# Attention outputs turned by transposing transfers instead of TensorE, and the first gate tile's transfers in another order

**Trace summary.** One profiled execution on the slowest core, in us unless ns is written; L12 is line 12 of the kernel. 1 busy time (PEld: TensorE's weight loads), 2 busy tenths in 40 slices (PEclk: granted clock), 3 DMA queues, 4 the chain that ended last, 5 costly groups with the idle time before them and its releaser, 6 DMA issues.

```text
span 2937.5 us, 64851 instructions; the slowest of 8 cores (2902.4 to 2937.5 us)
## 1 busy us (share of the span) xinstructions
PE 2840.2 (97%) x19274; PEld 1608.3 (55%) x19274; DVE 1660.8 (57%) x3433; ACT 1384.4 (47%) x2588; POOL 411.0 (14%) x529
## 2 busy tenths in 40 slices
PE   5999999999999999999899999999999999899997
PEld 2444444446666666666565665666666555444443
DVE  5745443526777667777886676576584244333333
ACT  3433211016777677777665655555566300133333
POOL 0000000000000110001121111112111133122222
PEclk9999999999999999999999999999999999999999
DMA  7575553544423642435355465466456676844342
GB/s 206 175 189 153 121 119 97 131 103 109 93 53 87 119 81 66 92 89 94 76 125 121 107 137 124 105 135 139 106 130 131 199 220 199 246 127 109 113 108 88
DMA packets 243808, 368.83 MB, mean 126 GB/s; under 512 B 70896, under 2 KB 192880, under 8 KB 235376
## 3 DMA queue, kind: packets, MB, share of 16 engines
q1 hardware_dynamic: 185680, 255.62, 29.7%
q0 software_dynamic: 26432, 94.29, 19.7%
q10 hardware_dynamic: 31360, 14.68, 1.8%
HBM read 381.08 MB, written 97.12 MB: 163 GB/s over the span
## 4 chain that ended last, share of the span: by engine, by line
PE 87%; DMA 5%; DVE 4%; issue 2%; ACT 1%; DVEq 0%; SPq 0%; ACTq 0%; POOLq 0%
PE ps L1333 34%; PE ps L1330 15%; PE ps L1380 10%; PE ps L1358 9%; PE ps L1429 6%; PE ps L1462 6%; PE ps L1438 5%; DMA arena<-MK_s 2%; DVE arena L1737 1%; DVE arena L1723 1%; DMA arena<-GT_s 1%; PE ps L1472 1%; DMA arena<-arena 1%; DMA arena<-w_main 0%; PE ps L1447 0%
## 5 line engine op out<-in xcount | busy, mean ns | idle before, releaser
L1333 PE MATMUL ps<-arena 128*128 128x384 bf16 (+1 forms) x6400 | 1420.2, 346 | 7.9 <-DVE arena L1781 3.6
L1333 PEld LDWEIGHTS ps<-arena 128*128 128x128 bf16 x6400 | 623.2, 98 | 415.4 <-issue 20.0
L1595 ACT ACTIVATE arena<-arena 128x384 bf16<-128x384 f32 (+3 forms) x880 | 533.2, 620 | 226.6 <-DVE arena L1827 194.2
L1380 PEld LDWEIGHTS ps<-arena 128*128 128x128 bf16 x5408 | 442.5, 98 | 319.0 <-issue 48.0
L1380 PE MATMUL ps<-arena 128*128 128x129 bf16 x5408 | 597.0, 221 | 19.4 <-DVE arena L1847 14.0
L1599 ACT ACTIVATE arena<-ps 128x384 bf16<-128x384 f32 (+3 forms) x880 | 438.2, 498 | 333.4 <-PE ps L1358 331.6
L1358 PE MATMUL ps<-arena 128*128 128x384 bf16 (+3 forms) x1760 | 582.1, 331 | 6.0 <-DVE arena L1827 5.8
L1827 DVE TENSOR_TENSOR arena<-ps,arena 128x384 f32<-128x384 f32 (+3 forms) x880 | 490.0, 566 | 164.2 <-PE ps L1358 154.2
L1330 PE MATMUL ps<-arena 128*128 128x512 bf16 x2048 | 494.1, 382 | 10.0 <-DVE arena L1737 5.1
L1847 DVE TENSOR_TENSOR arena<-arena 128x384 bf16<-128x384 bf16 (+2 forms) x832 | 341.1, 424 | 209.5 <-ACT arena L1599 191.3
L1330 PEld LDWEIGHTS ps<-arena 128*128 128x128 bf16 x2048 | 200.8, 98 | 213.9 <-issue 22.8
(11 more groups left out here) (112 smaller groups left out, 1694.7 us busy)
## 6 DMA issues: line engine op xcount, KB each, us to landing
arena<-w_main POOLq DMA_DIRECT2D x96, 512.0 KB, 6.0
arena<-MK_s SPq DMA_DIRECT2D x80, 384.0 KB, 5.4
arena<-V_s SPq DMA_DIRECT2D x16, 1032.0 KB, 5.7
arena<-w_v POOLq DMA_DIRECT2D x32, 512.0 KB, 10.1
arena<-x_T SPq DMA_DIRECT2D x16, 1024.0 KB, 8.8
arena<-SG_s SPq DMA_DIRECT2D x16, 832.0 KB, 7.0
arena<-x_tok SPq DMA_DIRECT2D x13, 1024.0 KB, 5.7
arena<-x_T SPq DMA_DIRECT2D x16, 768.0 KB, 6.8
```

The lines of the kernel that those rows point to most:

```text
L1333: ins = e.matmul(pk[:, 0:w], lhsT=B.wk[P.wk[gk, a] % 3][:, c, :], rhs=B.hT[t][:, c, :], start=(c == 0), stop=(c == NCH - 1))
L1380: ins = e.matmul(ps[b][:, col:col + 129], lhsT=B.PT[n % 6][:, j * 128:(j + 1) * 128], rhs=B.V[par][:, kt, :], start=(kt == 0 and j == j0), ...
L1595: e.activation(out=B.PT[n % 6][:, c_lo:w], in_=B.Sp[n % 3][:, c_lo:w], func=AF.Exp, bias=B.ccol[:, i, kt:kt + 1], scale=1.0).then_inc(a_P, 1)
```

**Old kernel.**

- Time, median of 3 runs: 2944.14 us (2940.56 to 2948.09)
- The profiled execution: its time, its span: 2939.3 us, 2937.5 us
- Spans of even cores 0, 2, 4, 6: 2906.8, 2907.2, 2905.2, 2902.4 us
- Spans of odd cores 1, 3, 5, 7: 2933.2, 2937.5, 2933.2, 2923.9 us
- Granted TensorE clock, mean of a core: 0.991 to 0.994
- Busy on core 3: PE, DVE, ACT, POOL: 97%, 57%, 47%, 14%
- Chain that ended last: PE, DMA, DVE, issue: 87%, 5%, 4%, 2%

**Computes.**

```python
def reference(x, p, positions, g_norm, w_in, b_f, w_branch_a, w_branch_b, w_out,
              g_ple, w_ple_gate, w_ple_up, g_final):
    B, S, _ = x.shape                       # 4, 4096; D_MODEL 2048
    for i in range(DEPTH):                  # DEPTH = 1
        h = rmsnorm(x, g_norm[i])
        proj = h @ w_in[i]
        qa, ka, va, za, qb, kb, vb, fb, zb, ga, gb = jnp.split(proj, SPLIT_POINTS, axis=-1)
        ...
        oa = moba_attention(qa, ka, va).transpose(0, 2, 1, 3).reshape(B, S, WA)   # 8 heads of 128
        ya = (oa * jax.nn.silu(za)) @ w_branch_a[i]
        ...
        ob = fox_attention(qb, kb, vb, logf).transpose(0, 2, 1, 3).reshape(B, S, WB)  # 8 heads of 128
        yb = (ob * jax.nn.silu(zb)) @ w_branch_b[i]

        mixed = jax.nn.sigmoid(ga) * ya + jax.nn.sigmoid(gb) * yb
        x = x + mixed @ w_out[i]

        pg = jax.nn.sigmoid(rmsnorm(x, g_ple[i]) @ w_ple_gate[i])
        x = x + (p[i] @ w_ple_up[i]) * pg
    return rmsnorm(x, g_final)
```

**Patch.** Right after a tile's output is divided, SyncE starts a transposing transfer of `On` into `GT` (new item D). Ten steps after the tile's end, instead of two, VectorE multiplies `GT` by `ZS` in place (item T), and the store follows. TensorE has no part in it any more, and no bank is used for it. Some buffers lie 16 bytes further on. At the end, the first two output tiles take their last two chunks from the mix buffers in SBUF instead of through `MT_s`; the gate weights are asked for in other places among SyncE's transfers; and the last transposition of `h2` is issued ahead of two output stores instead of behind one of them.

```diff
                     add(("O", o))
+                    add(("D", o))
...
-                    turn_due.append((n + 2, o))
+                    turn_due.append((n + 10, o))
...
     def turn_tile(self, o):
-        self.open_slot(("T", o))
-        self.close_slot(("T", o), "v_gt", o + 1)
         self.items.append(("T", o))
...
# SyncE
+            elif kind == "D":
+                o = it[1]
+                n = TILES[P.qtiles[o][1]][1]
+                e.wait_ge(v_On, P.oend[o])
+                if o >= 2:
+                    e.wait_ge(d_gt[o % 2], 16 * (o // 2))
+                e.dma_start_transpose(out=B.GT[o % 2][:, 0:128 * n].rearrange("p (j q) -> p j q", q=128),
+                                      in_=B.On[o % 2][:, 0:n, :].rearrange("p j d -> p (j d)")).then_inc(d_ot[o % 2], 16)
...
         e.dma_start(out=mxt[0][:, 0:14, :], in_=MT_s[0][:, 0:14, :]).then_inc(d_mx0, 16)
+        def gate_weights(b):
+            e.dma_start(out=PGr[:, :, b * 512:(b + 1) * 512],
+                        in_=PG_s[:, :, b * 512:(b + 1) * 512].rearrange("c p t -> p c t")).then_inc(d_pg[b], 16)
         e.wait_ge(pe_ya, units)
+        gate_weights(0)
+        e.dma_start(out=upr, in_=UP_s.rearrange("c p t -> p c t")).then_inc(d_tail, 16)
         e.dma_start(out=gple, in_=g_ple).then_inc(d_gple, 16)
         e.wait_ge(v_ta, units)
         e.wait_ge(p_mix, units // 2)
+        e.dma_start(out=mxt[1][:, 0:14, :], in_=MT_s[1][:, 0:14, :]).then_inc(d_mxt[1], 16)
         stores_done(e, d_mts, 16)
-        e.dma_start(out=mxt[0][:, 14:16, :], in_=MT_s[0][:, 14:16, :]).then_inc(d_mxt[0], 16)
         tokens(1)
-        mixed(1)
-        for b in range(4):
-            e.dma_start(out=PGr[:, :, b * 512:(b + 1) * 512], ...).then_inc(d_pg[b], 16)
-            if b == 0:
-                e.dma_start(out=upr, in_=UP_s.rearrange("c p t -> p c t")).then_inc(d_tail, 16)
+        gate_weights(1)
+        mixed(2)
         tokens(2)
+        e.wait_ge(d_h2T, 16)
+        gate_weights(2)
+        gate_weights(3)
+        e.wait_ge(pe_o, 8)
         e.dma_start(out=gfin, in_=g_fin).then_inc(d_gfin, 16)
-        mixed(2)
         for t in range(no):
             if t + 3 < no:
                 mixed(t + 3)
-            if t + 1 < no:
+            if t + 1 < no - 1:
                 e.wait_ge(d_h2T, 16 * (t + 1))
                 e.wait_ge(v_h2, t + 2)
...
+            if t == no - 3:
+                e.wait_ge(d_h2T, 16 * (no - 1))
+                e.wait_ge(v_h2, no)
+                e.dma_start_transpose(out=mxt[no % 2], in_=h2).then_inc(d_h2T, 16)
             e.wait_ge(v_y, t + 1)
...
# TensorE
-            elif kind == "T":
-                ...
-                e.wait_ge(v_On, P.oend[o])
-                for j in range(TILES[P.qtiles[o][1]][1]):
-                    ins = e.transpose(out=pk[:].bitcast(BF16)[:, j * 128:(j + 1) * 128], in_=B.On[o % 2][:, j, :],
-                                      identity=identb[:])
-                ins.then_inc(pe_g, 1)
...
         def first_out_tile():
             for c in range(NCH):
                 if c == 14:
-                    e.wait_ge(d_mxt[0], 16)
+                    e.wait_ge(p_mix, units // 2)
+                rows = mxt[0][:, c, :] if c < 14 else mix[c % 2][:, 0:128]
...
-        e.wait_ge(v_ta, units)
+        e.wait_ge(v_ta, units - 4)
...
# VectorE, item O
                 if o >= 2:
-                    e.wait_ge(pe_g, P.done["T", o - 2])
+                    e.wait_ge(d_ot[o % 2], 16 * (o // 2))
...
# VectorE, item T
                 e.wait_ge(v_z, P.zcount["Z", i, t, 0])
-                if o >= 2:
-                    e.wait_ge(d_gt[o % 2], 16 * (o // 2))
-                e.wait_ge(pe_g, s)
-                e.tensor_tensor(out=B.GT[o % 2][:, 0:w], in0=ps[P.bank[it]][:].bitcast(BF16)[:, 0:w],
+                e.wait_ge(d_ot[o % 2], 16 * (o // 2 + 1))
+                e.tensor_tensor(out=B.GT[o % 2][:, 0:w], in0=B.GT[o % 2][:, 0:w],
                                 in1=B.ZS[i % 2][:, q:q + w], op=ALU.mult).then_inc(v_gt, 1)
```

More of the change, by code:

```diff
@@ L137, in memory @@
             m["SQ"] = at + 32768
-            at = put(at, [("KT1", nk * 256), ("V1", nk * 258 + 2), ("Q1", q), ("ZS1", q), ("CROW", 6144), ("P", 6144),
+            at = put(at, [("KT1", nk * 256), ("V1", nk * 258 + 18), ("Q1", q), ("ZS1", q), ("CROW", 6144), ("P", 6144),
                           ("SP", 6144), ("ON", 2048), ("GT", 2048), ("MASK", 8192), ("TAB", 8192)])
@@ L141, in memory @@
             m["RT"] = m["TAB"]
-            assert m["SQ"] + 12288 <= at <= 155728, at
-            put(155728, [("WK", 12288), ("TZ", 4096), ("SG", 2048), ("WV", 16384), ("VST", 8256), ("T12", 4096),
+            assert m["SQ"] + 12288 <= at <= 155744, at
+            put(155744, [("WK", 12288), ("TZ", 4096), ("SG", 2048), ("WV", 16384), ("VST", 8256), ("T12", 4096),
                          ("SEL", 2432), ("FLOG", 1024), ("CCOL", 1024)])
@@ L157, in memory @@
             put(131072, [("WV", 16384), ("VST", 8256)])
-            put(155728, [("WK", 12288), ("XST", 32768), ("KST", 2048)])
+            put(155744, [("WK", 12288), ("XST", 32768), ("KST", 2048)])
             put(m["XST"], [("T12", 4096), ("RT", no * 1024), ("MASK", 12288)])
@@ L813, in build_program @@
     ri = sb("ri", [128, 2], F32)
-    ARENA = 207440
+    ARENA = 207456
     arena = sb("arena", [128, ARENA // 4], F32)
@@ L854, in build_program @@
     d_gt = [sem("d_gt%d" % i) for i in range(2)]
+    d_ot = [sem("d_ot%d" % i) for i in range(2)]
     d_sg = [sem("d_sg%d" % i) for i in range(3)]
@@ L934, in build_program @@
     PGr = bf_at(77824, 32768).rearrange("p (c t) -> p c t", t=D)
[L935 to L938, removed]
+    wabr = [bf_at(155744 + 4096 * i, 2048).rearrange("p (c t) -> p c t", t=128) for i in range(3)]
+    mix = [bf_at(168032 + 4864 * i, 2432) for i in range(2)]
+    sgl = [bf_at(177760 + 9728 * i, 4864).rearrange("p (w t) -> p w t", t=2432) for i in range(2)]
+    xt = [f32_at(a, 2048) for a in (197216, 174080, 182272)]
     upr = bf_at(143360, 4096).rearrange("p (c t) -> p c t", t=D)
@@ L945, in build_program @@
     sig = [bf_at(194560 + 1024 * i, 512) for i in range(2)]
-    junk2 = bf_at(205392, 512)
-    junk3 = bf_at(206416, 512)
+    junk2 = bf_at(205408, 512)
+    junk3 = bf_at(206432, 512)
     class Buffers:
@@ L1229, in sync_program @@
         e.wait_ge(p_mix, units // 2)
+        e.dma_start(out=mxt[1][:, 0:14, :], in_=MT_s[1][:, 0:14, :]).then_inc(d_mxt[1], 16)
         stores_done(e, d_mts, 16)
-        e.dma_start(out=mxt[0][:, 14:16, :], in_=MT_s[0][:, 14:16, :]).then_inc(d_mxt[0], 16)
         tokens(1)
-        mixed(1)
-        for b in range(4):
-            e.dma_start(out=PGr[:, :, b * 512:(b + 1) * 512],
-                        in_=PG_s[:, :, b * 512:(b + 1) * 512].rearrange("c p t -> p c t")).then_inc(d_pg[b], 16)
-            if b == 0:
-                e.dma_start(out=upr, in_=UP_s.rearrange("c p t -> p c t")).then_inc(d_tail, 16)
+        gate_weights(1)
+        mixed(2)
         tokens(2)
+        e.wait_ge(d_h2T, 16)
+        gate_weights(2)
+        gate_weights(3)
+        e.wait_ge(pe_o, 8)
         e.dma_start(out=gfin, in_=g_fin).then_inc(d_gfin, 16)
-        mixed(2)
         for t in range(no):
@@ L1244, in sync_program @@
                 mixed(t + 3)
-            if t + 1 < no:
+            if t + 1 < no - 1:
                 e.wait_ge(d_h2T, 16 * (t + 1))
                 e.wait_ge(v_h2, t + 2)
[L1248 to L1253, removed]
+                e.wait_ge(pe_pg, 8 * (t + 1))
+                e.dma_start_transpose(out=h2T, in_=h2).then_inc(d_h2T, 16)
+            if t == no - 3:
+                e.wait_ge(d_h2T, 16 * (no - 1))
+                e.wait_ge(v_h2, no)
+                e.dma_start_transpose(out=mxt[no % 2], in_=h2).then_inc(d_h2T, 16)
             e.wait_ge(v_y, t + 1)
@@ L1406, in tensor_program @@
                 pk = bank(it)
+                if i == 8:
+                    e.wait_ge(d_constb, 16 * 2)
                 e.wait_ge(v_sel, 2 * (i - 7))
@@ L1437, in out_tile @@
                 for c in range(NCH):
-                    ins = e.matmul(ps[b][:], lhsT=mxt[t % 2][:, c, :], rhs=WOr[:, c, b * 512:(b + 1) * 512],
+                    rows = mix[c % 2][:, 128:256] if t == 1 and c >= 14 else mxt[t % 2][:, c, :]
+                    ins = e.matmul(ps[b][:], lhsT=rows, rhs=WOr[:, c, b * 512:(b + 1) * 512],
                                    start=(c == 0), stop=(c == NCH - 1))
@@ L1444, in first_out_tile @@
                 if c == 14:
-                    e.wait_ge(d_mxt[0], 16)
+                    e.wait_ge(p_mix, units // 2)
+                rows = mxt[0][:, c, :] if c < 14 else mix[c % 2][:, 0:128]
                 for b in range(4):
-                    ins = e.matmul(ps[b][:], lhsT=mxt[0][:, c, :], rhs=WOr[:, c, b * 512:(b + 1) * 512],
+                    ins = e.matmul(ps[b][:], lhsT=rows, rhs=WOr[:, c, b * 512:(b + 1) * 512],
```

(11 more changed lines are left out.)

**After the run.** Change in run time: +3.7%.

| | before | after |
|---|---|---|
| Time, median | 2945.23 us (4 runs) | 3055.47 us (4 runs, 3047.69 to 3422.97) |
| Ratio | | 1.0366, 95% interval 1.0331 to 1.0402 |
| Profiled execution: its time, its span | 2939.3, 2937.5 us | 3054.02, 3052.3 us |
| Spans of the even cores | 2902.4 to 2907.2 us | 2877.5 to 2881.5 us |
| Spans of the odd cores | 2923.9 to 2937.5 us | 3045.2 to 3052.3 us |

The highest run of after, 3422.97 us, had a lower clock on all cores and is not in the ratio. The kernel became 3.7% slower. The even cores became 26.5 us faster; the odd ones, which set the time, about 118 us slower (means of four).

A forecast was written before the change was run, and what follows sets the result against it. The prediction took TensorE to bound the kernel, with the odd cores setting the time. Its terms, 11 + 4 - 3 + 5 - 2.5 + 2 = 16.5 us, gave about 2927 us from 2944 us, range 2911 to 2943 us.

The forecast's parts named there:

- 11 us for the 208 turning matmuls of an odd core: Attention stage, odd cores: 208 TensorE matmuls of 128 columns, at 0.054 us each, fall away, giving 11 us.
- the further 4 us for idle time around these matmuls: Attention stage: TensorE stood 6.3 us idle before the turning matmuls; 4 us of it was counted as gain.
- counted with 16 us: Attention stage: an even core loses 304 turning matmuls, about 16 us, so it stays ahead of the odd cores.
- Most should be in time: Attention stage: 64 transposing transfers have about 9 us each before VectorE reads them; new waits cost 3 us.
- The way to a slower kernel that the prediction named: Attention stage: small transfers take 13.6 us under load, VectorE stands before each product; about 2990 us; slower: chance 0.11.
- a gain of 4.5 us: Final stage: 5 us from a faster transposing transfer, minus 2.5 us for gate weights, plus 2 us from two small terms.
- late gate weights: Final stage: weight blocks 2 and 3 (4 MB) are asked for only as the transposing transfer lands; 2 to 3 us lost.
- With weights kept back the transfer should take about 8.1 us: Final stage: the transposing transfer before the first gate tile falls from 13.61 us to about 8.1 us, giving 5 us.
- the last two terms: Final stage: the shortcut for the last two chunks gives 1 us, the earlier last transposition 1 us.

**Why the prediction was wrong.**

**Main cause.** The kernel became 3.7% slower because the transposing transfer of each head's last tile goes out on the odd cores in the same microsecond as GpSimd's weight casts (in 15 of 16 heads). These last transfers take 16.6 us in the median (up to 21.3 us), those of the other tiles 2.4 to 3.3 us. VectorE came to the product of such a tile, ten steps behind its end, 7.4 to 9.7 us after the transfer was issued. So it stood 8 us per head, 138 us in all, and TensorE lost 100 us of it (its waits for VectorE's sums and masks went from 19.8 us on the slowest core before to 119.9 us on the slowest core after). Moving only the time of the product, to 20 steps for these 16 tiles, brought the kernel to 2938.5 us. Moving only the casts, held back to a head's 27th step, brought it to a ratio of 0.9993 to before (0.9955 to 1.003). Moving only the next head's keys left it at 3050.7 us.

**11 us for the 208 turning matmuls of an odd core: not measured alone, but not contradicted; the net gain of their stage was 4 to 11 us.** With the product of the last tiles at 20 steps, the windows of the odd cores lasted 1652.1 us instead of 1663.1 us in the mean of one execution each, 11.1 us less. This is a net figure, with old and new waits in it, and the further 4 us for idle time around these matmuls cannot be seen in it. With the casts held back the same stage lasted 1658.8 us, 4.3 us less. The even cores, counted with 16 us, gained 26.5 us over the whole. Before, the VectorE of even core 0 had stood 106 us before products of turned tiles, that of odd core 3 27 us; that this is why the even cores gained more was not tried.

**"Most should be in time", 3 us of new waits: this step failed.** The prediction gave a transfer 9 us and took 8.1 us, the median of transfers of 512 KB in the final stage, as more than these small ones would need. The 9 us was about right (7.4 to 9.7 us), the median of the small ones was 4.1 us, and 47 of 64 products waited for nothing. But VectorE's new waits came to 138 us instead of 3 us. A median of the final stage was carried over to a place with other traffic. The profile before had the warning, in the loads of a head's keys and of its values (size, median us to landing):

```profile
arena<-KT_s SPq DMA_DIRECT2D x16, 608.0 KB, 16.2
arena<-V_s SPq DMA_DIRECT2D x16, 1032.0 KB, 5.7
```

The keys were asked for just when the casts went out (on core 5 before, at 876.5 and 874.8 us in one head), and moved away from the casts in the changed kernel they landed in 5.2 us. Nothing on an engine waited for them in the profile before, so the delay was free; the change put a transfer with a reader some nine microseconds behind it in the same place. The even cores, whose step takes about 1.9 us, had twice the time for a transfer: on core 0 the longest took 21.0 us, but VectorE waited only twice, 10.7 us in all.

**The way to a slower kernel that the prediction named, with a chance of 0.11 for a slower kernel, was the right one, with a wrong price.** It said that transfers of 13.6 us would make VectorE stand, and took 1 us of TensorE for each of 64 tiles, 2990 us. It was the last tile of each head with 8 us, and a further cost that this price had not: the granted clock. TensorE stood 3.3 to 11.8 us in each of 15 heads. The clock fell to 1.2 GHz during the stand (in one head 1.1 us behind it) and stayed there for 3.4 to 13.7 us, of which 2.6 to 6.0 us, 63 us in all, lay behind the stand. The mean granted clock of core 5 fell from 0.992 over 2933.2 us to 0.974 over 3052.3 us, that is from 23 to 79 us of lost full speed; what of it fell into the stands cost nothing. By the 63 us the clock cost at most 32 us (an estimate: half of them). By the windows, which grew by 112 us, some 23 us are left for it when 100 us of waits and the 11 us gained are taken off (an estimate too).

**The final stage, predicted with a gain of 4.5 us (5 from an earlier transposed `h2`, minus 2.5 for late gate weights, plus 2): wrong.** That part alone, put into the kernel before, measured 1.0009 (0.9994 to 1.0025). The step that failed is "With weights kept back the transfer should take about 8.1 us": it took 16.4 us on the slowest core of the changed kernel and 18.9 us on core 5 with this part alone, before 13.6 us. Two of the four weight blocks were kept back, but what stood ahead of them moved. Gate block 0 and the 1 MB of `UP_s` were now asked for at 2640.6 us, ahead of the last store of the mix, issued at 2642.5 us. That store landed after 16.1 us, while the slowest of before took 10.4 us. SyncE waits for it before it asks for `x_tok` and gate block 1, so these came at 2658.6 us and later and met the transposition of `h2`. This is read from the order and the times of the transfers, which are the same with this part alone (store 16.5 us); no run moved these transfers by themselves. TensorE's wait for the transposed `h2` did shrink, from 7.6 to 4.6 us, but only because TensorE came to it later: the second output tile waited 3.8 us for its mix (5.3 us on core 5 with this part alone), where before the wait was 0.5 us. The late gate weights cost 2.0 us, as predicted in size. So were the last two terms: before, TensorE waited 1.2 us ahead of the first output tile and 1.2 us for the last transposition, and both waits are gone. In sum TensorE's idle time in this part did not fall (9.6 us with this part alone, 9.2 us before), and the odd cores took 410.5 us for it instead of 407.9 us.

**What stays open.** With the wait of the last tiles gone by the 20 steps, the odd cores reached the branch products 10 us earlier, but these took 188.9 instead of 182.5 us: their loads of `GT_s` kept TensorE waiting 6.4 us on one core, before 1.9 us. With the casts held back they took 188.6 us. In the changed kernel itself, where the odd cores reach this stage 110 us later, it took 182.4 us. The even core of the pair begins its final stage about 30 us earlier than before, just ahead of this time; whether the two meet in DRAM was not tried. So even with its wait cured the change gained nothing that can be told from the kernel before.

**Why a small transfer waits so long.** From 785 to 790 us in the changed kernel, while casts and a last tile's transfer were under way, as many packets of one queue as of the other began, 36 and 36, with 85.6% and 1.1% of the engines' time, since one cast packet of 32 KB took 3.8 us and one of 256 bytes 0.024 us. The page "DMA: Bandwidth & Descriptors" of the Trainium skill, section "Queues, rings and completion order", says that each of the 16 DMA engines takes turns between its queues packet by packet. The trace agrees, as its records of the two queues alternate. Its section "Issuing engines are not separate DMA queues" says that transfers of SyncE, ScalarE and GpSimd run on the same engines; the last tile's transfer, on another queue than the casts and 5 to 7 times slower beside them, agrees with that.

**What to carry to other kernels.**

Before work is moved from an engine to a transfer, find what else the queues carry at each of the times it would be issued, and size it by the transfers seen there (here the keys, 16.2 us in the median and up to 20.8 us), not by the median of the same kind elsewhere. A delay without a reader in the profile of before is a warning, since a change may add the reader. And an instruction that waits for nothing is not held at its place in the list: placed at a head's 27th step, the casts still went out with the last tile's transfer in six heads. To space transfers, give the issuer something to wait for.

**What the runs showed of the hardware.**

- A transposing transfer of 96 KB from SBUF to SBUF takes 2.3 us when nothing runs beside it and 12.5 to 21.3 us beside 1.5 to 2 MB of casts from DRAM to DRAM.
- The large part of the casts moves in packets of 32 KB, each of which holds one DMA engine for 3.3 us in the mean (the 48 of one head). A transfer cut into 384 packets of 256 bytes waits for its turns among them.
- With each of 15 stands of TensorE of 3.3 to 11.8 us the granted clock fell to 1.2 GHz for 3.4 to 13.7 us, and 2.6 to 6.0 us of this lay behind the stand; its mean over the windows was 0.965 on core 5, before 0.996.
